# A decoder trunk on one core: another room and place for a retention state, another order of splits, another beginning and end

**Profiler page.** How to read it: one execution, slowest core, us unless ns; L and a number is a source line. 1 busy time by engine, 2 the same in 40 slices (tenths; PEclk the granted TensorE clock), 3 DMA queues, 4 the chain that set the end, 5 groups by cost and what they waited for, 6 DMA issues and landing times.

```text
span 1498.6 us, 28596 instructions
## 1 busy us (share of the span) xinstructions
PE 1471.1 (98%) x11806; PEld 1400.8 (93%) x11806; DVE 841.6 (56%) x969; ACT 659.2 (44%) x675; POOL 144.5 (10%) x269
## 2 busy tenths in 40 slices
PE   8999999999999999999999999999998999999998
PEld 7999999999677999999999999999986789999998
DVE  6555445456456665555465554554664566655543
ACT  5444346434236454443454444463341554544432
POOL 1000000242232000000000000003432300000000
PEclk9999999999999999999999999999999999999999
DMA  8555454687697455554555544547868935555452
GB/s 289 168 168 164 155 171 157 221 275 237 220 330 247 142 168 169 168 162 157 159 168 168 168 161 155 181 151 247 270 202 284 310 132 169 169 162 159 154 174 85
DMA packets 240928, 284.66 MB, mean 190 GB/s; under 512 B 8096, under 2 KB 223456, under 8 KB 240832
## 3 DMA queue, kind: packets, MB, share of 16 engines
q1 hardware_dynamic: 219136, 212.48, 44.4%
q0 software_dynamic: 21216, 69.49, 13.9%
q10 hardware_dynamic: 480, 1.34, 0.2%
HBM read 275.02 MB, written 8.26 MB: 189 GB/s over the span
## 4 chain that ended last, share of the span: by engine, by line
PE 88%; DMA 4%; ACT 3%; DVE 2%; issue 2%; POOLq 1%; POOL 0%; SPq 0%; ACTq 0%; DVEq 0%
PE ps L780 26%; PE ps L782 25%; PE ps L781 25%; PE ps L945 3%; DMA attn_s<-in_state_ret 2%; PE ps L1032 2%; PE ps L955 2%; ACT w_hi L518 1%; DVE w_lo L1330 1%; DMA kv<-in_cache_k 1%; POOLq L458 1%; PE ps L931 1%; DMA gain_rows<-in_g_ffn 0%; DMA kv<-in_cache_v 0%; PE ps L1133 0%
## 5 line engine op out<-in xcount | busy, mean ns | idle before, releaser
L780 PE MATMUL ps<-h_hi,w_hi 128*128 128x288 f32 x2112 | 638.3, 302 | 1.6 <-DVE w_lo L1330 0.8
L781 PE MATMUL ps<-h_hi,w_lo 128*128 128x288 f32 x2112 | 623.9, 295 | 0.0
L782 PE MATMUL ps<-h_lo,w_hi 128*128 128x288 f32 x2112 | 622.3, 295 | 0.0
L1330 DVE TENSOR_TENSOR w_lo<-raw,w_hi 128x2048 fp32r<-128x2048 f32 (+1 forms) x195 | 438.2, 2247 | 265.8 <-ACT w_hi L518 265.8
L518 ACT ACTIVATE w_hi<-raw 128x2048 fp32r<-128x2048 f32 (+1 forms) x195 | 366.4, 1879 | 399.6 <-PE ps L782 399.5
L780 PEld LDWEIGHTS ps<-h_hi,w_hi 128*128 128x128 f32 x2112 | 397.1, 188 | 22.7 <-issue 20.6
L781 PEld LDWEIGHTS ps<-h_hi,w_lo 128*128 128x128 f32 x2112 | 398.1, 189 | 0.6
L782 PEld LDWEIGHTS ps<-h_lo,w_hi 128*128 128x128 f32 x2112 | 398.5, 189 | 0.0
L782 PE MATMUL ps<-arena,w_hi 128*128 128x288 f32 x704 | 208.6, 296 | 0.0
L780 PE MATMUL ps<-arena,w_hi 128*128 128x288 f32 x704 | 208.3, 296 | 0.0
L781 PE MATMUL ps<-arena,w_lo 128*128 128x288 f32 x704 | 205.5, 292 | 0.0
(11 more groups left out here) (217 smaller groups left out, 1318.8 us busy)
## 6 DMA issues: line engine op xcount, KB each, us to landing
raw<-in_w_ffn SPq DMA_DIRECT2D x103, 1024.0 KB, 5.3
raw<-in_w_in SPq DMA_DIRECT2D x44, 1024.0 KB, 6.8
kv<-in_cache_k POOLq DMA_DIRECT2D x128, 256.0 KB, 3.8
kv<-in_cache_v POOLq DMA_DIRECT2D x128, 256.0 KB, 4.9
raw<-in_w_ffn SPq DMA_DIRECT2D x32, 896.0 KB, 4.9
raw<-in_w_o SPq DMA_DIRECT2D x8, 1024.0 KB, 5.2
attn_s<-in_state_ret SPq DMA_DIRECT2D x8, 512.0 KB, 10.1
out<-attn_s SPq DMA_DIRECT2D x8, 512.0 KB, 7.7
```

The lines of the kernel that those rows point to most:

```text
L780: pe.matmul(out, w, x, start=start, stop=False)
L781: pe.matmul(out, wl, x, start=False, stop=False)
L782: return pe.matmul(out, w, xl, start=False, stop=stop)
L1330: dve.tensor_tensor(w_lo[:, at, 0:n], raw[:, at, 0:n], w_hi[:, k % 2, 0:n].bitcast(F32), ALU.subtract)\
```

**Timings so far.**

| what | value |
| --- | --- |
| time, median of 3 runs (lowest to highest) | 1501.31 us (1499.09 to 1503.3) |
| the profiled execution: time, span | 1500.42 us, 1498.6 us |
| TensorE matmul busy | 1471.1 us (98%) |
| TensorE weight load busy | 1400.8 us (93%) |
| VectorE busy | 841.6 us (56%) |
| ScalarE busy | 659.2 us (44%) |
| GpSimd busy | 144.5 us (10%) |
| mean granted clock of TensorE | 0.993 |
| bytes moved, mean rate | 284.66 MB, 190 GB/s |
| PE share of the chain that ended last | 88% |

**Computes.**

```python
def decoder_layer(x, ...):
    x = x + 0.5 * swiglu(rmsnorm(x, g_ffn1), w1_ffn1, w3_ffn1, w2_ffn1)      # 1024 -> 2816 -> 1024
    h = rmsnorm(x, g_mix)
    z = h @ w_in                                                             # 1024 -> 5632
    qa, ka, va, qr, kr, vr, gr, gate_a, gate_r = jnp.split(z, ...)
    oa = attend(rms(qa), rms(ka), va)          # block-sparse attention; the sample reads 8 pages of 128 per sequence
    o_r, s_new = retain(qr, kr, vr)            # the sample reads and updates state (8, 4 heads, 128, 128)
    o_r = head_groupnorm(o_r, gn_gain, gn_bias) * jax.nn.silu(gr)
    merged = jax.nn.sigmoid(gate_a) * (oa @ w_pa) + jax.nn.sigmoid(gate_r) * (o_r @ w_pr)
    x = x + merged @ w_o
    x = x + 0.5 * swiglu(rmsnorm(x, g_ffn2), w1_ffn2, w3_ffn2, w2_ffn2)
    return x, ka, va, s_new
```

**Modification.** It has four parts. (1) State 0 gets a place of its own, in columns of `z` that the gates' slabs 16 and 17 fill later; it is loaded ahead of slab 17, states 1 to 3 are loaded later into the two places in `attn_s`, and the store of the prompt's state goes behind slab 21's load. VectorE waits for the store of state 0 ahead of the eviction of slab 16. (2) ScalarE rounds the slab `PROJ` ahead of `prompt_transposed(1)`, and `PROJ + 1` ahead of the last two sigmoids. (3) At the beginning, the last rows of `stage` and a tile `first_rows` are zeroed, so that all transposes are 128 by 128; the first gain is loaded ahead of `x_sample` and transposed after the first two chunks; the big part of the constants is loaded by SyncE behind the first FFN's up slabs; ScalarE makes one tiny activation early, and rounds the first half slab ahead of `rms(0, 0)`. (4) At the end the last two chunks of `xT` are added, transposed, copied and stored one by one.

```diff
+Y_COLS = ((0, 256), (256, 512), (512, 768), (768, 896), (896, 1024))
...
-        state = attn_s[:, 0:2048].rearrange("p (a b e) -> p a b e", a=2, b=8)
+        states = [attn_s[:, at:at + 1024].rearrange("p (b e) -> p b e", b=8) for at in (0, 1024)]
+        first_state = z[:, ZGA + 4:ZN, :].rearrange("p c t -> p (c t)")[:, 0:1024].rearrange("p (b e) -> p b e", b=8)
+        state = (first_state, states[0], states[1], states[0])
...
                 up_slabs(0, UP1)
+                if layer == 0:
+                    sp.dma_start(const[:, n_first:], consts[:, n_first:]).then_inc(consts_loaded.sem, 16)
                 down_slabs(0, DOWN1)
...
-                for m in range(18):
+                for m in range(17):
                     z_slab(m)
-
+                load_state(0)
+                z_slab(17)
+                sp.wait_ge(sm_tr.sem, sm_tr.after(layer, 2))
+                load_state(1)
+                z_slab(18)
+                load_state(2)
+                store_state(0)
+                z_slab(19)
+                store_state(1)
+                sp.wait_ge(state_stored[1].sem, state_stored[1].after(layer, 1))
+                load_state(3)
+                z_slab(20)
+                store_state(2)
+                z_slab(21)
                 sp.wait_ge(state_p_read.sem, state_p_read.after(layer, 1))
                 sp.dma_start(state_prompt[ds(layer, 1), 0].rearrange("l h d e -> d (l h) e"),
                              state_p).then_inc(state_p_stored.sem, 16)
-                sp.wait_ge(sm_tr.sem, sm_tr.after(layer, 2))
-                load_state(0)
-                z_slab(18)
-                load_state(1)
-                store_state(0)
-                next_state(2)
-                z_slab(19)
-                store_state(1)
-                next_state(3)
-                z_slab(20)
-                store_state(2)
-                z_slab(21)
                 store_state(3)
...
         def _(pool):
+            pool.memset(first_rows[:, :], 0.0).then_inc(gain_zeroed.sem, 1)
...
         def _(act):
-            for dst, src in ((const[:, 0:n_first], consts[:, 0:n_first]),
-                             (stage[0:TS, 2, :], x_sample.rearrange("b s d -> (b s) d"))):
-                act.dma_start(dst, src).then_inc(x_loaded.sem, 16)
+            act.dma_start(const[:, 0:n_first], consts[:, 0:n_first]).then_inc(x_loaded.sem, 16)
+            act.wait_ge(gain_zeroed.sem, 1)
+            act.dma_start(first_rows[0:DEPTH * KC, :], g_ffn1.rearrange("l (c p) -> (l c) p", p=P)).then_inc(first_gain.sem, 16)
+            act.dma_start(stage[0:TS, 2, :], x_sample.rearrange("b s d -> (b s) d")).then_inc(x_loaded.sem, 16)
...
-            act.dma_start(const[:, n_first:], consts[:, n_first:]).then_inc(consts_loaded.sem, 16)
+            act.wait_ge(zeroed.sem, 2)
+            act.activation(mx[:, 0:1], small[:, 0, 0:1], ACT.Copy)
...
                 if layer == 0:
+                    act.wait_ge(first_half.sem, 16)
+                    act.activation(w_hi[:, 0, 0:4 * CW], raw[:, 0, 0:4 * CW], ACT.Copy).then_inc(first_hi.sem, 1)
                     act.wait_ge(gains_done.sem, 1)
                     rms(0, 0, G_FFN1)
-                    act.wait_ge(first_half.sem, 16)
-                    act.activation(w_hi[:, 0, 0:4 * CW], raw[:, 0, 0:4 * CW], ACT.Copy).then_inc(first_hi.sem, 1)
...
                 hi_slab(ZIN + 21)
                 prompt_exp(1)
+                hi_slab(PROJ)
                 prompt_transposed(1)
                 prompt_out(1)
                 heads_out(1)
...
                 act.activation(oa_hi[:, :, :], oT, ACT.Copy).then_inc(oa_hi_done.sem, 1)
-                hi_slab(PROJ)
+                hi_slab(PROJ + 1)
                 act.wait_ge(z_done.sem, z_done.after(layer, evicted(Z_SLABS)))
                 act.activation(z[:, ZV:ZV + 4, :], z[:, ZV:ZV + 4, :], ACT.Sigmoid)
...
         def _(pe):
             pe.wait_ge(x_loaded.sem, 16 * 3)
-            pe.wait_ge(first_gain.sem, 16)
-            pe.transpose(ps[:, 7, T:T + DEPTH * KC], gain_rows[0:DEPTH * KC, :], ident[0:DEPTH * KC, 0:DEPTH * KC]).then_inc(first_tr.sem, 1)
+            pe.wait_ge(rows_zeroed.sem, 2)
             for c in range(KC):
...
                 for t in range(3):
-                    rows = P if t < 2 else TS
-                    last = pe.transpose(ps[:, c, t * P:t * P + rows], stage[0:rows, t, c * P:(c + 1) * P], ident[0:rows, 0:rows])
+                    last = pe.transpose(ps[:, c, t * P:(t + 1) * P], stage[:, t, c * P:(c + 1) * P], ident)
                 if c % 2:
                     last.then_inc(first_tr.sem, 1)
+                if c == 1:
+                    pe.wait_ge(first_gain.sem, 16)
+                    pe.transpose(ps[:, 7, 3 * P:4 * P], first_rows[:, :], ident).then_inc(first_gain_tr.sem, 1)
...
         def _(dve):
+            dve.memset(stage[32:64, 2, :], 0.0).then_inc(rows_zeroed.sem, 1)
+            dve.memset(stage[64:128, 2, :], 0.0).then_inc(rows_zeroed.sem, 1)
...
                 if layer == 0:
-                    rms(0, 0, G_FFN1)
                     dve.wait_ge(first_hi.sem, 1)
                     dve.tensor_tensor(w_lo[:, 0, 0:4 * CW], raw[:, 0, 0:4 * CW], w_hi[:, 0, 0:4 * CW].bitcast(F32), ALU.subtract)\
                        .then_inc(first_split.sem, 1)
+                    rms(0, 0, G_FFN1)
...
                 ret_state(1)
+                dve.wait_ge(state_stored[0].sem, state_stored[0].after(layer, 1))
                 z_half(16, 0)
...
+            dve.wait_ge(last_half.sem, 1)
+            dve.scalar_tensor_tensor(xT[:, KC - 2, :], ps[:, 6, 0:T], 0.5, xT[:, KC - 2, :], ALU.mult, ALU.add).then_inc(x_done.sem, 1)
             dve.wait_ge(slab_used.sem, slab_used.after(DEPTH, 0))
-            dve.scalar_tensor_tensor(xT[:, KC - 2:KC, :], ps[:, 6:8, 0:T], 0.5, xT[:, KC - 2:KC, :], ALU.mult, ALU.add).then_inc(x_done.sem, 1)
+            dve.scalar_tensor_tensor(xT[:, KC - 1, :], ps[:, 7, 0:T], 0.5, xT[:, KC - 1, :], ALU.mult, ALU.add).then_inc(x_done.sem, 1)
             rows_out(DP - 1)
+            rows_out(DP)
```

More of the change, by code:

```diff
@@ L220, in trunk @@
         stage = over("stage", [P, 3, D_MODEL], F32, 0)
+        first_rows = over("first_rows", [P, P], F32, 24 * chunk)
         y_rows = kv[:, :, :, :].rearrange("p s j n -> p (s j n)")[:, 0:3 * D_MODEL].rearrange("p (t d) -> p t d", t=3)
@@ L289, in trunk @@
         kv_stored = signal("kv_stored", 4, 0, 16)
-        state_loaded = [signal(f"state_loaded{s}", 2, 0, 16) for s in range(2)]
-        state_stored = [signal(f"state_stored{s}", 2, 0, 16) for s in range(2)]
+        state_loaded = [signal(f"state_loaded{h}", 1, 0, 16) for h in range(H_R)]
+        state_stored = [signal(f"state_stored{h}", 1, 0, 16) for h in range(H_R)]
         state_p_stored = signal("state_p_stored", 1, 0, 16)
@@ L333, in trunk @@
         first_tr, gains_done, zeroed = signal("first_tr"), signal("gains_done"), signal("zeroed")
+        rows_zeroed, gain_zeroed, first_gain_tr = signal("rows_zeroed"), signal("gain_zeroed"), signal("first_gain_tr")
+        last_half = signal("last_half")
         y_tr, y_act, y_dve, y_stored = signal("y_tr"), signal("y_act"), signal("y_dve"), signal("y_stored", 1, 0, 16)
@@ L344, in trunk @@
         v_pages = cache_v.rearrange("l n p h d -> (l n) p (h d)")
+        n_first = C_AT["ones"][0] + C_AT["ones"][1]
         block = ctx.enter_context(nc.Block())
@@ L373, in up_slabs @@
                             load(layer, 0, first + s, up[f][s], (0, KC), 0)
-                    sp.wait_ge(gains_loaded.sem, 16 * 8)
+                    sp.wait_ge(gains_loaded.sem, 16 * 9)
                     with sp.Fori(0, UP_PAIRS // 2) as t:
@@ L398, in load_state @@
                     src = state_ret[ds(layer, 1), :, h, :, :].rearrange("l b d e -> d (l b) e")
-                    sp.dma_start(state[:, h % 2], src).then_inc(state_loaded[h % 2].sem, 16)
+                    sp.dma_start(state[h], src).then_inc(state_loaded[h].sem, 16)
                 def store_state(h):
@@ L403, in store_state @@
                     sp.dma_start(state_sample[ds(layer, 1), :, h, :, :].rearrange("l b d e -> d (l b) e"),
[L404 to L409, removed]
-                for m in range(18):
-                    z_slab(m)
+                                 state[h]).then_inc(state_stored[h].sem, 16)
+                for m in range(17):
+                    z_slab(m)
+                load_state(0)
[12 more added lines that the diff above has]
+                z_slab(21)
                 sp.wait_ge(state_p_read.sem, state_p_read.after(layer, 1))
@@ L435, in _ @@
                 down_slabs(1, DOWN2)
-            for i in range(DP):
-                cols = slice(i * CW, (i + 1) * CW)
+            for i, (a, b) in enumerate(Y_COLS):
                 sp.wait_ge(y_act.sem, i + 1)
-                sp.dma_start(y_prompt[0, :, cols].rearrange("(t p) d -> p t d", p=P), y_rows[:, 0:2, cols]).then_inc(y_stored.sem, 16)
```

(67 more changed lines are left out.)

**After the run.** The edit saved 1.7% of the run time.

| what | before | after |
| --- | --- | --- |
| median of 4 runs each (lowest to highest) | 1500.2 us (1498.7 to 1503.3) | 1475.2 us (1473.53 to 1475.83) |
| profiled execution: time, span | 1500.42, 1498.6 us | 1473.53, 1471.9 us |
| TensorE matmul busy | 1471.1 us | 1461.2 us |
| mean granted clock | 0.993 | 1.00 |

The change takes 25.0 us away; the ratio is 0.9829 (95% interval 0.981 to 0.9848). The forecast of 1484 us had the side right and the size too small; its range began at 1477 us.

What follows compares the result with a forecast made beforehand. TensorE, busy for 98% of the span, was taken as the bound. Terms of 5 + 3 + 5.5 + 3 + 0.5 + 1.5 + 0.9 = 19.4 us, taken as 17, gave 1484 us, 8 times in 10 between 1477 and 1493.

Steps and rivals of the forecast that it cites:

- Bound by TensorE: Whole kernel: TensorE is busy for 98% of the span, so only what the matmuls wait for and lost clock can be won.
- The wait for the state falls away: State blocks, both layers: issuing state 0 earlier into its own room removes the last wait for its load, 5 us.
- 3 us for the clock behind that wait: Around the state waits: 3 us of about 4.7 us of work lost to the lower clock comes back.
- 2.4 us off the whole sum: Transfers around the state load: they stay crowded and may delay value pages, so 17 us is taken instead of 19.4.
- The 4.7 us: Around the state waits: work lost at granted clocks of 0.77 for 10 us and 0.88 for 20 us.
- Projection: Projection slabs, two layers: earlier splits give 5.5 us of idle time, 3 us of clock and 0.5 us for the last short wait.
- Beginning 1.5 us, finish 0.9 us: Two ends: earlier table load and weight split give 1.5 us; halving the last addition, transposes and copy gives 0.9 us.
- The way to slower: Slab 16's eviction: waiting for state 0's store stalls VectorE, weights and pages are late, about 1506 us; chance of slower 0.02.

**Why the prediction was right in its side and too small.**

The main cause of the 25.0 us is that TensorE, 98% busy before, lost its idle time in the mixing stage of both layers, and with the idle time the half-level clock that came with it. The idle time was the wait for state 0 (5.9 us) and the wait for the projection's weight splits (5.6 us, and 0.8 us ahead of the second slabs); the clock held back about 9.3 us of work in four stretches. Undoing the state part alone in the changed kernel cost 9.9 us, undoing the projection's order alone 10.8 us, and beginning and finish alone gave 4.3 us on the kernel before. That these add up to 25.0 us is partly chance: each is uncertain by one or two us, and the parts do not simply add. The state part alone gave 11.8 us on the kernel before, and beginning and finish added to that kernel gave only 1.7 us more.

- **Bound by TensorE, so only waits and clock can be won.** Right: busy time fell by 9.9 us with the same number of matmuls, the rest was idle time.
- **The wait for the state falls away, 5 us.** Right, 5.9 us: no state read waits any more. The early load into its own room does it. With the store of the prompt's state moved back the kernel took 1475.5 us, the same as the changed one.
- **3 us for the clock behind that wait, and 2.4 us off the whole sum because the crowded transfers would pass a wait on to the value pages.** This is the step that failed, by size. The clock there held back 5.9 us of work: in the two stretches at half level TensorE was busy for 11.8 us, and none of them was left. The 4.7 us from which the 3 us were taken was too low already, as it came from averages over 400 to 410 us and 1120 to 1140 us, while the clock was at half from 397.9 to 404.7 us and from 1135.2 to 1141.9 us: each window missed about 2 us. The 2.4 us were taken off for a delay that did not come: value pages waited 2.6 us before and 0.3 us in the changed kernel's profiled run, its fastest. With the store of the prompt's state moved back they waited 2.3 us, although the first state was still loaded 15 us earlier than before. So it is not shown that the early load shortens these waits, and what they are in the changed kernel's other runs is not known. By the two traces the value and state stages gained 6.3 us in layer 0 and 7.6 us in layer 1, where 8 us had been counted for both ahead of the discount. Runs spread here. With the state part undone the half-level stretches were 3.3 us each and the part was worth 9.9 us; alone on the kernel before it was worth 11.8 us.
- **Projection: 5.5 us of idle time, 3 us of clock, 0.5 us for the second wait.** The sum of 9 us was close (5.2 us in each layer by the traces, 10.8 us by undoing it), but the 3 us for the clock rested on a wrong mechanism: they were counted as if full clock over the first slab would give time back by itself. The start of the second slab was set by its split, which ScalarE made behind the first split, a table load and two sigmoids, and the sigmoids waited 3 us for VectorE, which had its own split of the first slab to do. With matmuls filling the gap, the clock stayed full over the whole first slab, and TensorE waited 1.97 us instead of 0.41 for the second split. In the kernel with only the state part changed, the second slab began 8.5 us after the first with half clock in layer 0 and with full clock in layer 1. With the order of the splits changed it began 6.35 us after the first. So the gain behind the gap needed the earlier second split; how much of it would have been there with a lower clock is not shown. Behind the longer wait the clock does cost: where it fell after 1.97 us of waiting for the second split, the third slab came 1.5 us late.
- **Beginning 1.5 us, finish 0.9 us.** The traces agree: the first triple of matmuls started at 14.23 instead of 15.58 us, and from the start of the last addition to the end of the span it is 4.2 instead of 5.2 us. The two parts alone measured 4.3 us on the kernel before (95% interval 2.7 to 6.1 us) and 1.7 us on top of the state part. The difference is not settled; the profiled run of the two parts alone, the slowest of ten, was 2.3 us shorter in its span than the profile before.
- **The way to slower** (VectorE held up by the store of state 0, weights and pages delayed) did not occur: the store was issued at 401.39 us and the evictions behind it caused no wait of TensorE. Its price does not add up either: 5 us for each of two layers is 10 us, and with no other gain that is 1511 us, with the gains counted elsewhere about 1500 us, not 1506.

Added without the discount, the terms gave 1482 us, from the 1501.3 us that the prediction started from. Sized by the two traces they are 5.9 us for the state waits, 5.9 us for the clock there, 2.3 us for value pages, 10.4 us for the projections, and 1.4 and 1.0 us for the two ends: 26.9 us, where the spans differ by 26.7 us. The terms that were most in error are the clock at the state waits (3 instead of 5.9 us) and the discount (2.4 us for a delay that did not come).

The Trainium skill, page "TensorE: Matmul & The Clock Gate", section "HAM oscillation — how this bites in real kernels", says that waits for transfers between groups of matmuls take the clock down, so that the next group starts at the lower level. The traces here agree for the two state waits, 2.35 and 3.51 us long, with half clock behind both. With these waits filled the clock stayed up there.

**What to carry to other kernels.**

Where a busy engine's clock falls behind a gap, look at what ends the next wait before counting the clock as a gain. Behind the state reads nothing else was late, and keeping the clock up by filled waits gave 2.8 and 2.6 us for two stretches that held about 3 us of lost work each. Ahead of a second dependency that is late anyway (the next slab's split) it was worth nothing. Read the clock in stretches cut to where it falls: an average over 10 or 20 us hides its length, and a window that begins too late misses part of it. A load that waits for its place, and not for its turn, is best given a place that is idle at that time. And a wait that is shorter in one trace, of the fastest run, is no gain until another run shows it.

**What the runs showed of the hardware.**

- The granted clock was either 0.50 or 1.00 in every stretch cut to its edges; values between were averages.
- Waits shorter than 2 us were enough at times: the clock fell behind 1.97 us of waiting in layer 1 of the kernel with filled gaps, and stayed up behind a wait of the same length in layer 0.
- Like waits were followed by unlike stretches at half level: 6.8 and 6.7 us with 2.35 and 3.51 us of waiting in the kernel before, 3.3 us with 3.25 us in both layers when the state part was undone, and 3.2 us or none behind the same 2.8 us gap in two layers of one execution. What decides it is not settled by these runs.
- The time spreads with it. The kernel before ranged from 1497.1 to 1503.3 us with a clock of 0.990 to 0.996; the changed one, always at 1.00, ranged over 2.3 us. Of ten runs with filled gaps the two slowest, 1500.0 and 1501.16 us, were the two at 0.995 and 0.996.
